# Gate matrices built tile by tile between the next tile's queries, with four score buffers

### What is the reference?

```python
qh = (xb @ w_q).reshape(PEER_TOKENS, PEER_HEADS, 2, PEER_HALF)
s = jnp.einsum('thpd,hpnd->thpn', qh, sub_keys).astype(jnp.float32)
s1, i1 = lax.top_k(s[:, :, 0], PEER_TOPK)
s2, i2 = lax.top_k(s[:, :, 1], PEER_TOPK)
cand = (s1[..., :, None] + s2[..., None, :]).reshape(PEER_TOKENS, PEER_HEADS, PEER_TOPK * PEER_TOPK)
sc, ci = lax.top_k(cand, PEER_TOPK)
e = i1[ci // 16] * 128 + i2[ci % 16]          # take_along_axis
gate = jax.nn.softmax(sc, axis=-1)
ue, ve = u[e], v[e]
act = gelu(jnp.einsum('thkd,td->thk', ue, xb))
return jnp.einsum('thk,thkd->td', (gate * act), ve)
```

### What does the change do?

The order of the front becomes one dense tile at a time. DVE writes the one-hots of a tile right after that tile is routed, and then searches the next tile. PE scores two units of the second tile, builds G of the first, does the other units up to the next mark in BEFORE_G, builds the next G, and so on; ACT and the loads on SyncE follow this order. Dense tiles get four score buffers (scm) for two. The units of the last pass have half the size (one chunk for two tiles in layer 0, two chunks for one tile in layer 1), so that there are twice as many, and each block of the value loop searches one, for one in every second block. In layer 0 the exponential of the first gathered tile's gates stands on ACT ahead of the last quarter of the units of the last pass. The number of one-hot buffers (HOTS = 3) is the same in both kernels, and every computation is kept.

```diff
@@ -1401,10 +1401,9 @@
         self.ng, self.nd = len(self.GT), len(self.DT)
         self.SEQ = self.DT + [self.GT[0]] + self.GT[:0:-1]
         self.passes = [[p] for p in range(self.nd + 1)] + [list(range(self.nd + 1, self.nt))]
-        self.units = [(p, m, 4 // len(self.passes[p])) for p in range(self.nd + 2)
-                      for m in range(0, 2 * PH, 4 // len(self.passes[p]))]
+        self.size = [4] * (self.nd + 1) + [2 // len(self.passes[-1])]
+        self.units = [(p, m, self.size[p]) for p in range(self.nd + 2) for m in range(0, 2 * PH, self.size[p])]
         self.first = [[u[0] for u in self.units].index(p) for p in range(self.nd + 2)] + [len(self.units)]
-        self.ahead = 2 if layer == 0 else 0
         self.homes = [t for t in self.DT + self.GT] + ([4, 5] if layer == 1 else [])
         self.total = self.ng * PICKS
         self.early = 0
@@ -1447,10 +1446,12 @@
     KIND1 = NTX
     REST = first[nd + 1]
     SEARCH2 = NU - REST
-    CAND2 = [0, 2 * SEARCH2, 44]
+    CAND2 = [0, SEARCH2, 44]
     EXP_BLOCK = [0, CAND2[1] + 7, CAND2[2] + 7]
     CHUNKS = 16 * (nd + 2)
-    CHUNKS_AHEAD = min(CHUNKS, plan.chunks_done(REST + plan.ahead - 1) + 3)
+    AHEAD = 4 if layer == 0 else 0
+    BEFORE_G = [first[1] + 2] + [first[d + 2] for d in range(1, nd - 1)] + [REST + AHEAD]
+    PER_UNIT = plan.size[-1]
 
     upto = plan.upto
 
@@ -1464,11 +1465,11 @@
         gelus = core.ring[:, 14336:14336 + 4 * nd * P].rearrange("p (a n) -> p a n", a=4)
         skT = work[:, 0:2048].rearrange("p (m n) -> p m n", n=KEYS)
         qT = work[:, 2048:3072].rearrange("p (a n) -> p a n", a=2)
-        sc2 = work[:, 3072:7168].rearrange("p (n x) -> p n x", x=512)
+        sc2 = work[:, 3072:7168].rearrange("p (n x) -> p n x", x=256)
         rows = work[:, 7168:9216].rearrange("p (a d) -> p a d", a=2)
         hot = core.ring[:, 6144:6144 + HOTS * 2048].rearrange("p (v a t n) -> p v a t n", v=HOTS, a=2, t=8)
         wqb = work[:, 10240:13312].rearrange("p (a c n) -> p a c n", a=3, c=DC)
-        scm = work[:, 13312:14336].rearrange("p (a x) -> p a x", a=2)
+        scm = [work[:, at:at + 512] for at in (13312, 13824, 9216, 9728)]
         fTo = work[:, 14336:16384].rearrange("p (c t) -> p c t", c=DC)
         pieces = core.ring[:, 0:4096].rearrange("p (a j t) -> p a j t", a=2, t=16)
         sc0 = core.ring[:, 4096:6144].rearrange("p (n x) -> p n x", x=512)
@@ -1536,7 +1537,7 @@
 
             p = units[n][0]
             if p < nd:
-                x = scm[:, n % 2, :]
+                x = scm[n % 4]
             elif p == nd:
                 x = sc0[:, n - first[nd], :]
             else:
@@ -1579,12 +1580,19 @@
                 sp.dma_start(wqb[:, x % 3], core.dram[f"wqm{layer}"][x % 16].rearrange("p (c n) -> p c n", c=DC)).then_inc(
                     s_wq[x % 3], 16)
 
-            for x in range(CHUNKS_AHEAD):
-                load_wq(x)
-                if x == 18 and KIND1 < nt:
-                    sp.wait_ge(S["fn"], KIND1)
-                    norm_rows(1)
-
+            loaded = [0]
+
+            def load_wq_for(units_done):
+
+                while loaded[0] < min(CHUNKS, plan.chunks_done(units_done - 1) + 3):
+                    x = loaded[0]
+                    load_wq(x)
+                    if x == 18 and KIND1 < nt:
+                        sp.wait_ge(S["fn"], KIND1)
+                        norm_rows(1)
+                    loaded[0] += 1
+
+            load_wq_for(BEFORE_G[0])
             sp.wait_ge(S["added"], nt)
             sp.wait_ge(S["mixed"], nt)
             for kind in range(kinds):
@@ -1597,10 +1605,11 @@
             for j in range(4):
                 load_v(j)
             for e in range(NE):
+                if e % 8 == 0:
+                    load_wq_for(BEFORE_G[e // 8])
                 sp.wait_ge(S["Ge"], 4 * (e + 1))
                 sp.dma_start(gd[e], pieces[:, e % 2].rearrange("p j t -> p (j t)")).then_inc(s_piece[e % 2], 16)
-            for x in range(CHUNKS_AHEAD, CHUNKS):
-                load_wq(x)
+            load_wq_for(NU)
             for i in range(2):
                 sp.wait_ge(s_piece[i], 16 * (NE // 2))
             sp.wait_ge(S["s"], NU)
@@ -1704,8 +1713,8 @@
 
             def move_s(n):
                 act.wait_ge(S["s"], n + 1)
-                if 2 <= n < first[nd]:
-                    act.wait_ge(S["found"], n - 1)
+                if 4 <= n < first[nd]:
+                    act.wait_ge(S["found"], n - 3)
                 dst = unit_scores(n)
                 nc.scalar.activation(dst, bank_s(n)[:, 0:dst.shape[1]], ACT.Copy).then_inc(S["sc"], 1)
 
@@ -1785,25 +1794,25 @@
                     gate_exp(0, pk[:, 0, 2])
                 root(pos + 1)
             move_f(nt - 1)
-            move_units(first[1], first[2])
-            move_picks(0)
-            for p in range(2, nd + 1):
-                move_units(first[p], first[p + 1])
-            if nd == 3:
-                gate_exp(2, pk[:, 0, 2])
-            move_picks(1)
-            move_units(REST, REST + plan.ahead)
-            scale_hots(0)
-            scale_hots(1)
             for d in range(nd):
+                lo = first[1] if d == 0 else BEFORE_G[d - 1]
+                move_units(lo, min(BEFORE_G[d], REST))
+                if d == 2:
+                    gate_exp(2, pk[:, 0, 2])
+                    move_units(REST, BEFORE_G[d])
+                move_picks(d)
+                scale_hots(32 * d)
+                scale_hots(32 * d + 1)
                 for q in range(32):
-                    if d == 1 and q == 28 and nd == 3:
-                        move_picks(2)
-                    if 32 * d + q + 2 < 32 * nd:
+                    if q + 2 < 32:
                         scale_hots(32 * d + q + 2)
                     move_G(d, q)
-            move_units(REST + plan.ahead, NU)
-            gate_exp(nd, gate[:, 0])
+            move_units(BEFORE_G[nd - 1], NU - SEARCH2 // 4)
+            if layer == 0:
+                gate_exp(nd, gate[:, 0])
+            move_units(NU - SEARCH2 // 4, NU)
+            if layer == 1:
+                gate_exp(nd, gate[:, 0])
             for i in range(2):
                 act.wait_ge(s_piece[i], 16 * (NE // 2))
             act.wait_ge(S["hspill"], 16 * nt)
@@ -2074,19 +2083,19 @@
                 normalise(pos)
             for step in range(routed, 13):
                 route_dense(0, step)
-            for d in range(1, nd):
-                search_pass(d)
-                for step in range(13):
-                    route_dense(d, step)
             for d in range(nd):
+                if d > 0:
+                    search_pass(d)
+                    for step in range(13):
+                        route_dense(d, step)
                 for w in range(16):
                     one_hots(d, w)
             search_pass(nd)
             for step in range(13):
                 route_gathered(0, 0, nd, step)
             for j in range(NB):
-                if j % 2 == 0 and j // 2 < SEARCH2:
-                    search(REST + j // 2)
+                if j < SEARCH2:
+                    search(REST + j)
                 for g in range(1, ng):
                     if 0 <= j - CAND2[g] < 13:
                         if j == CAND2[g]:
@@ -2174,8 +2183,7 @@
                 for a in range(3):
                     last = nc.tensor.transpose(bank[:, 4 + d % 2, a * P:(a + 1) * P], pk[:, d % 2, a, :], core.ident[:])
                 last.then_inc(S["tpk"], 1)
-                if d < 2:
-                    pe.wait_ge(S["pT"], d + 1)
+                pe.wait_ge(S["pT"], d + 1)
 
             def build_G(d):
                 for q in range(32):
@@ -2222,22 +2230,18 @@
                 mixed_out(pos)
                 turn_f(pos - 1)
             turn_f(nt - 1)
-            score_units(first[1], first[2])
-            turn_picks(0, first[2])
-            for p in range(2, nd + 1):
-                score_units(first[p], first[p + 1])
-            turn_picks(1, first[nd + 1])
-            if plan.ahead:
-                score_units(REST, REST + plan.ahead)
-            pe.wait_ge(S["fT"], nt)
             pe.wait_ge(S["gated"], nt)
-            build_G(0)
-            if nd == 3:
-                turn_picks(2, REST + plan.ahead)
-            for d in range(1, nd):
+            for d in range(nd):
+                lo = first[1] if d == 0 else BEFORE_G[d - 1]
+                score_units(lo, min(BEFORE_G[d], REST))
+                if d == nd - 1 and AHEAD:
+                    score_units(REST, REST + AHEAD)
+                turn_picks(d, BEFORE_G[d])
+                pe.wait_ge(S["fT"], nt)
                 build_G(d)
             pe.wait_ge(S["pT"], nd)
-            score_units(REST + plan.ahead, NU)
+            score_units(REST + AHEAD, NU - SEARCH2 // 4)
+            score_units(NU - SEARCH2 // 4, NU)
             pe.wait_ge(S["sc"], NU)
             score_block(0)
             score_block(1)
```

### What did one profiled run look like?

The page is one execution under the profiler, slowest core; times in us unless marked ns, Lnnn a source line. Parts: engine busy times, 40 slices in busy tenths (PEclk is TensorE's granted clock), DMA queues, the critical chain, the costliest instruction groups (busy, mean ns, idle before and its releaser), DMA issues. The chain is left out here.

```text
span 4387.3 us, 46670 instructions
## 1 busy us (share of the span) xinstructions
PE 3820.1 (87%) x16385; PEld 2563.6 (58%) x16385; DVE 3076.2 (70%) x5492; ACT 1077.8 (25%) x3168; POOL 1617.6 (37%) x1125
## 2 busy tenths in 40 slices
PE   6985679889889989999999996898888888988987
PEld 4875657568765445454444443676776555655654
DVE  5878767568979987796777762153898866656663
ACT  2324333112921211111111112231181111111111
POOL 4325446200015555464555542200003534434431
PEclk7997889999999999999999997989999999999998
DMA  3110046547469999999999991203559999999995
GB/s 131 58 49 1 1 143 200 188 140 227 205 255 417 414 410 416 412 417 412 419 417 416 416 377 58 84 1 107 165 229 359 415 417 417 419 414 417 418 415 200
DMA packets 350598, 1214.97 MB, mean 277 GB/s; under 512 B 24928, under 2 KB 164384, under 8 KB 263328
## 3 DMA queue, kind: packets, MB, share of 16 engines
q0 software_dynamic: 92160, 671.13, 36.6%
q1 hardware_dynamic: 254464, 527.25, 32.9%
q10 hardware_dynamic: 3744, 13.63, 0.8%
HBM read 1160.43 MB, written 51.48 MB: 276 GB/s over the span
## 5 line engine op out<-in xcount | busy, mean ns | idle before, releaser
L2209 PE MATMUL peer_bank<-h,peer_work 128*128 128x512 f32 x2560 | 1196.8, 616 | 192.0 <-POOL peer_work L1660 191.9
L1649 POOL DMA_INDIRECT ring<-in_uv,peer_idx x508 | 727.7, 1432 | 1320.2 <-DVE peer_idx L1971 918.4
L2209 PEld LDWEIGHTS peer_bank<-h,peer_work 128*128 128x128 f32 x2560 | 504.1, 198 | 767.0 <-issue 540.9
L2047 DVE CUSTOM_DVE_ANT_0 ring<-ring,peer_fb 128x1024 f32<-128x1024 f32 x508 | 656.4, 1292 | 47.1 <-DMA ring<-in_uv,peer_idx 45.7
L2200 PE MATMUL peer_bank<-peer_fTD,h 128*128 128x384 f32 (+1 forms) x2048 | 574.2, 434 | 6.4 <-DMA h<-in_uT 5.0
L2200 PE MATMUL peer_bank<-peer_fTD,peer_work 128*128 128x384 f32 (+1 forms) x2048 | 572.2, 432 | 0.0
L2019 DVE SCALAR_TENSOR_TENSOR peer_acc<-ring,peer_wts,peer_acc 128x1024 f32<-128x1024 f32 x313 | 424.0, 1354 | 210.7 <-ACT peer_wts L1722 210.3
L1660 POOL TENSOR_TENSOR peer_work<-ring,peer_work 128x384 f32<-128x384 f32 (+1 forms) x256 | 257.3, 1005 | 776.5 <-ACT ring L1765 434.0
L2200 PEld LDWEIGHTS peer_bank<-peer_fTD,h 128*128 128x128 f32 x2048 | 390.3, 191 | 209.2 <-issue 58.8
L2200 PEld LDWEIGHTS peer_bank<-peer_fTD,peer_work 128*128 128x128 f32 x2048 | 389.1, 190 | 203.3 <-issue 61.5
L1765 ACT ACTIVATE ring<-peer_bank 128x384 f32<-128x384 f32 (+1 forms) x256 | 111.9, 437 | 1435.4 <-PE peer_bank L2200 1435.4
(11 more groups left out here) (289 smaller groups left out, 5106.7 us busy)
## 6 DMA issues: line engine op xcount, KB each, us to landing
h<-in_vb SPq DMA_DIRECT2D x256, 512.0 KB, 9.2
peer_work<-in_wqm SPq DMA_DIRECT2D x144, 512.0 KB, 4.3
h<-in_uT SPq DMA_DIRECT2D x128, 512.0 KB, 9.7
peer_work<-in_uT SPq DMA_DIRECT2D x128, 512.0 KB, 8.3
att_ada<-in_ada_w SPq DMA_DIRECT2D x40, 1024.0 KB, 5.0
gd<-ring SPq DMA_DIRECT2D x40, 1024.0 KB, 3.8
peer_work<-gd SPq DMA_DIRECT2D x16, 1536.0 KB, 32.3
peer_work<-gd SPq DMA_DIRECT2D x16, 1024.0 KB, 27.3
```

The source lines that it names most:

```text
L1649: nc.gpsimd.indirect_dma_start(ring[plan.slot[p]], None, core.dram[f"uv{layer}"], bass.IndirectOffsetOnAxis(ap=idx[:, g % 2, k:k + 1], axi ...
L2047: nc.vector.tensor_tensor_reduce(u, u, fb[g % 2][:], 1.0, 0.0, ALU.mult, ALU.add, dots[:, g % 2, k:k + 1]).then_inc(S["dot"], 1)
L2209: last = nc.tensor.matmul(bank[:, 2 * d + half, :], W[:, j % 3, d * P:(d + 1) * P], v_slot[j % 4][:, half * 512:half * 512 + 512], start=( ...
```

### What were the times without the change?

| | |
|---|---|
| time, median of three | 4396.09 us |
| profiled execution: its time / its span | 4389.27 us / 4387.3 us |
| busy: PE / DVE / POOL / ACT | 3820.1 / 3076.2 / 1617.6 / 1077.8 us |
| front of layer 0, one-hots on DVE (L1996) | first at 1082.8 us; idle before them 3.9 us for PE and 2.5 us for ACT |
| one search unit of four lists on DVE | starts 886.33, ends about 891.5 us: 5.2 us |
| stretch 1100 to 1200 us (gate matrices) | PE 81.8, DVE 95.3, ACT 100.0 us busy of 100 |
| stretch 970 to 1000 us (search of the second tile) | DVE 16.5 us busy of 30 |
| stretch 3120 to 3150 us (the same, layer 1) | DVE 14.6 us busy of 30 |
| stretch 1300 to 1400 us (value loop) | PE 100.0, DVE 96.4 us busy of 100; DMA 418 GB/s |

### What happened to the run time?

The edit cost 0.58% of the run time.

The changed kernel takes 4422.46 us (median of four executions, 4415.97 to 4426.47) against 4396.37 us for the kernel before in the same comparison: a ratio of 1.0058, with a 95% interval of 1.0042 to 1.0074. It is 26.1 us slower.

A forecast was written before the change was run, and what follows sets the result against it. The prediction took PE to set the end of the front, with no work removed. Waits adding 20 us in layer 0, less 4 for the exponential, plus 14 in layer 1, made 30 us: 4426 us, range 4405 to 4444.

The forecast's parts named there:

- A shift of the last gate matrix shifts the end one for one: End of the front, before the value loop: PE sets that end, so a later last gate matrix delays it equally.
- DVE will wait 13 us for the third scored unit, and 3 for the next: After a gate stage, DVE searches two stocked units in 10.4 us, PE needs about 18: waits of 13 and 3 us.
- 9 us at the first tile, 2.5 at the second, 12 at the third, for turned picks: Layer 0's front, at the three tiles: DVE waits 9, 2.5 and 12 us, part of 40 us of waiting in all.
- 20 us more in layer 0: Layer 0's front: DVE waits 40 us against 19.5 before, so 20 us more.
- The exponential moved forward gives 4 us back: Layer 0: the earlier exponential lets the gathers start ahead of the gate load, taking back 4 us.
- 14 us more in layer 1: Layer 1's front, with two gate stages: the same sum of waits gives 14 us more.
- The four score buffers keep PE ahead, and the time falls to 4361 us: Opposite case, both fronts: no new wait arises and the old ones go, giving 4361 us; chance of faster 0.10.

### Why the prediction held, and which of its terms were off

The main cause: building the gate matrices tile by tile makes PE and DVE wait for each other at every border between two tiles. With the new order of the front, its loads and its four score buffers, but the last pass and the exponential as they were, the kernel took 4422.7 us against 4395.8 (1.0064, interval 1.0047 to 1.0081), the same as the full change (4422.5, 1.0058). With the small units and the moved exponential in the old order it took 4400.2 us (1.0008, interval 0.9999 to 1.0018). More score buffers in the old order were not run, so the part of the buffers is not shown by itself. In layer 0 the load of the first gates waits for PE's last key product, and up to it PE gained 6.0 us of waiting for one-hots (9.8 more ahead of the first set of each tile, 3.8 fewer inside), 6.3 us for chunks of w_q and 5.0 us for picks, against 17.7 us by which that product came later. Filling the 5.0 us with one unit of 9 us that PE had to do anyway brought the kernel to 4415.1 us (1.0038, interval 1.0024 to 1.0052, which overlaps a little with that of the full change, 1.0042 to 1.0074).

The forecast was 4426 us in a range of 4405 to 4444; 4422.5 was measured.

- "A shift of the last gate matrix shifts the end one for one": this held nearly. The last gate products came 17.2 and 9.5 us later in their fronts (layer 0, layer 1), the first value products 19.1 and 9.5, and the value loops between and behind them took 1820.3 for 1821.0 and 1061.8 for 1059.7 us. In layer 0 the load of the gates stands in between, and its length was not steady: from PE's last key product to POOL's first product it took 11.8 to 21.4 us in the seven kernels that were run.
- "DVE will wait 13 us for the third scored unit, and 3 for the next": 14.3 and 4.3 us. DVE searched its two units in stock from 1026.5 to 1036.7 us. PE began the next queries at 1031.9 and had the next scores ready at 1050.4.
- "9 us at the first tile, 2.5 at the second, 12 at the third, for turned picks": 7.4, 1.3 and 12.7 us. In sum 40.1 us of waiting, where 40 was forecast.
- "20 us more in layer 0": the shift was 19.1 us. The forecast reached it by DVE's waits for scores, picks and one-hot buffers, but the engine that the load of the gates waits for is PE, whose last product came 17.7 us later. DVE gained only 13.9 us of waiting in all, since 6.7 us of waiting for an exponential went at the same time, and the first gather, which hangs on DVE, came 10.6 us later. That the two sums agreed in size was in part luck. How little one of them decides was seen when the 16 us of units ahead of the third gate matrix were moved behind it: DVE waited 10.4 us less for turned picks, PE waited 5 us more for picks, and the kernel took 4421.5 us.
- "The exponential moved forward gives 4 us back": this step missed. The gathers did start 4.2 us ahead of the end of the last key product instead of 2.9 us behind it, but the first product of gelu and gate, which waits for the load of the gates, came 20.6 us behind the last key product, where it came 19.2 before. With the exponential and the last pass as they were, and all else changed, the kernel took 4422.7 us for 4422.5, so nothing of the 4 us came.
- "14 us more in layer 1": this term was too large, 9.5 us was measured. There the front ends with DVE's picks: the first gather was issued at 3319.4 us before and 3351.2 after, each time behind PE's last key product (3313.3 and 3347.2), and POOL issued six gathers ahead of its first product. DVE's waits grew by 11.8 us, from 15.2 to 27.0. The two misses pull opposite ways (16 us forecast for 19.1 in layer 0, 14 for 9.5 in layer 1), and that they nearly cancel in the sum is luck.
- "The four score buffers keep PE ahead, and the time falls to 4361 us": it did not come. In the new order PE has scored only two units of the next tile when a gate stage begins, and fills no buffer while it runs: PE, ACT and DVE are all in that stage (82, 100 and 95 of 100 us busy in the kernel before), and none makes stock for the next tile.

One belief of mine fell on the way. I thought that filling the stock of scores would bring nearly all the time back. With all of the next pass scored and searched ahead of the one-hots the kernel took 4444.2 us: PE then waited 12.9, 16.5 and 9.2 us for the first one-hots of the three stages. In that kernel DVE also lost 25.2 us to exponentials that came late in ACT's order, so it does not price the split alone. Whether a tile-by-tile order exists in which both engines stay fed was not settled.

### What carries over to other kernels?

In this kernel a stage in which all engines work in step was better run once, behind full queues, than cut into pieces between stages in which one engine works ahead of another: at a cut the engine behind starts empty, here for 14 us on DVE and 9 us on PE. Before such a reordering, write down for each border what every engine has in stock and how long it lasts, and add up the idle time of the engine that ends the stage. If the cut is needed, move work that the ending engine has to do anyway into its hole. A unit of 9 us moved there gave 7.4 us back by the median times (with intervals that overlap a little) and 4.1 us in that front by the profiles, while moving work away from the border gave nothing.

### What did the runs show of the hardware?

The clock falls behind a short hole on PE, here at almost no cost. In the changed kernel PE was busy for 2.17 of the 9 us from 1090 to 1099 us, and the mean granted clock of that stretch was 0.68, between its two levels of 1.2 and 2.4 GHz:

```profile
core 0: us, PE busy (x) PEld busy (x) DVE busy (x) ACT busy (x) POOL busy (x), PEclk, DMA share, GB/s
1036.00:1051.00 15.00, 12.39 (x109) 12.01 (x108) 0.70 (x5) 1.79 (x3) 0.00 (x0) 1.00 0.77 250
1090.00:1099.00 9.00, 2.17 (x10) 1.81 (x11) 7.57 (x12) 2.82 (x9) 0.00 (x0) 0.68 0.00 0
```

The first 64 gate products behind it took 10.69 us instead of 8.9 (four times 2.22). But the next set started 11.2 us behind the first, where four sets at the steady pace of 2.7 us make 10.9, and all 256 products of that gate matrix took 43.2 us from start to end, where those of the third took 42.9. In the steady part PE waits 0.49 us for every set of one-hots, and the slow products used up that wait. The first row is the other side of the border, DVE busy for 0.7 of 15 us. The Trainium skill, TensorE: Matmul & The Clock Gate, Part 1, says that the throttled clock is the default and that activity releases it; the fall of the granted clock behind PE's idle time agrees.

The load of the first gates (1.5 MB) runs beside the gathers that POOL issues at about the same time, and how long it holds back the first product varied more than I expected. The time from the end of the last key product of layer 0 to POOL's first product goes with the time at which the gathers started. Where they started 13.2 us ahead of that end it was 11.8 us (no units between the last two gate matrices) and 12.0 (searches ahead of the one-hots). Where they started 4.2 or 4.3 us ahead it was 20.6 (the full change), 21.1 (everything but the order) and 21.4 (one unit moved into PE's hole). But the kernel before and the one with the order alone both started them 2.9 us behind that end, and took 19.2 and 12.9 us. So the lead does not explain all of the difference, and the rest stays open. A short load also brings little: with the order alone the first value product came 9.6 us sooner behind the last transpose of rows, where the front begins, than in the full change (338.3 for 347.9), and the stretch from there to the same transpose in layer 1 took 15.2 us longer (1835.5 for 1820.3). The Trainium skill, DMA: Bandwidth & Descriptors, section Queues, rings and completion order, says that each DMA engine takes turns between its queues, packet by packet. That the load took 20.6 to 21.4 us where the gathers started 4 us ahead of it, and about 12 where they had started 13 us ahead, agrees with it; no run here shows the turns themselves.
